# Order of transfers and small vector steps around the two expert stages of a two-layer diffusion backbone

## What was changed

Layer 0: SyncE issues ahead units 14 and 15 only when the four gathers of group 0 have landed. The five steps that work out the gates go behind the steps that release the indices, and the conversion of the overflow count goes ahead of the table's product, so that the indices are released by their own last step.

Layer 1: h2 rows are stored inside the overflow branch alone. Ahead unit 12 is issued ahead of the output weights of the mixer instead of behind the first 12 expert units. The broadcasts of scale, shift and both gates carry the latent row (4 KB per partition) and not the context row. The load of final_g waits until unit 94 of 96 has arrived. Router products of tile 0 are issued ahead of the turning of tile 1; the second norm of tile 1 ("modulated") goes ahead of the router's steps, and the gates behind the first selection.

```diff
@@ -731,11 +731,11 @@
                     to_place(16)
                     done(sp, job("table", 0))
                     sp.wait_ge(s_addr, 1)
+                    for p in range(PACKS[0]):
+                        sp.wait_ge(s_gath[p], 16)
                     to_place(14)
                     to_place(15)
                 else:
-                    done(sp, job("hT", 1, 3, 1))
-                    to_place(12)
                     done(sp, job("wo", 1, 1, 1))
                     to_place(13)
                     to_place(14)
@@ -746,7 +746,6 @@
                     to_place(18)
                     taken(sp, job("logits", 1))
                     to_place(15)
-                    rows_kept(range(2))
                 for m in range(12 + len(AHEAD_UNITS[layer]), 3 * EXPERTS):
                     to_ring(m)
 
@@ -755,6 +754,10 @@
                 sp.wait_ge(s_idx, layer + 1)
                 count = sp.value_load(fullest[0:1, 0:1], min_val=0, max_val=4 * P)
                 with sp.If(count > S):
+                    if layer == 1:
+                        for t in range(2):
+                            sp.wait_ge(s_h2, 4 + t + 1)
+                            sp.dma_start(h2_d[1][t * P:(t + 1) * P, :], A(A_H2[1] + t * D, D)).then_inc(s_h2_out, 16)
                     done(sp, job("w2", layer, GROUPS - 1, PACKS[layer] - 1, 1))
                     with sp.Fori(0, TILES[layer] * P // S - 1) as b:
                         with sp.Fori(0, GROUPS) as g:
@@ -801,6 +804,8 @@
                     load_results()
                     columns(w_in_o, split_unit(j), R_QK * h)
                     columns(w_in_o, split_unit(j + 1), D + R_QK * h)
+            done(sp, job("hT", 1, 3, 1))
+            sp.dma_start(ahead_unit(1, 12), moe_w1[1, 0, 6 * P:7 * P, :]).then_inc(s_ahead[0], 16)
             for m in range(8):
                 rows(w_out_o, split_unit(OUT_J + m), 256 * m)
             moe_stream(1, U_MOE1)
@@ -846,9 +851,9 @@
                         pool.dma_start(mod_rows_d[a, s].rearrange("(j n) -> j n", n=256),
                                        mod_rows[s:P:32, a % 2, :]).then_inc(s_stored[a % 2], 16)
 
-            def broadcast(to, a, landed):
+            def broadcast(to, a, landed, n=2 * D):
                 pool.wait_ge(s_stored[a % 2], stored_value[a])
-                src = bass.AP(mod_rows_d.tensor, a * 2 * D, [[0, P], [1, 2 * D]])
+                src = bass.AP(mod_rows_d.tensor, a * 2 * D, [[0, P], [1, n]])
                 pool.dma_start(to, src).then_inc(landed, 16)
 
             load_ada_rows(0)
@@ -920,8 +925,9 @@
                     taken(pool, job("s", 4 * HEADS - 1))
                 else:
                     done(pool, job("ro", R_HEADS - 1, 1))
-                broadcast(A(A_BCA, 2 * D), 6 * layer + 4, s_ab)
-                broadcast(A(A_BCB, 2 * D), 6 * layer + 3, s_ab)
+                n = 2 * D if layer == 0 else D
+                broadcast(A(A_BCA, n), 6 * layer + 4, s_ab, n)
+                broadcast(A(A_BCB, n), 6 * layer + 3, s_ab, n)
 
             def second_gate(layer):
                 pool.wait_ge(s_mixed, 4 if layer == 0 else 6)
@@ -934,13 +940,14 @@
                         pool.dma_start(to, bass.AP(mod_rows_d.tensor, (5 * 2 + s_) * D + c0, [[0, P], [1, n]])
                                        ).then_inc(s_gate, 16)
                 else:
-                    broadcast(gate_rows, 11, s_gate)
+                    broadcast(bc_gate[:, 0, :], 11, s_gate, D)
 
             def experts(layer):
                 nt = TILES[layer]
                 if layer == 1:
                     done(pool, job("w2", 1, 0, 0, 1))
                     second_gate(1)
+                    arrived(pool, U_MOE1 + ring_place(1, 3 * EXPERTS - 2))
                     pool.dma_start(A(A_FINAL_G, D), bass.AP(final_g.tensor, 0, [[0, P], [1, D]])).then_inc(s_fin_g, 16)
                     return
                 pool.wait_ge(s_h2_out, 64)
@@ -1051,7 +1058,7 @@
             for h in range(1, R_HEADS):
                 low_values(h)
             done(pool, job("rv", R_HEADS - 1, 3))
-            broadcast(gate_rows, 8, s_gate)
+            broadcast(bc_gate[:, 0, :], 8, s_gate, D)
             second_norm_columns(1)
             router_weights(1)
             scale_and_shift(1)
@@ -1656,17 +1663,16 @@
                         at = (4 * half + k) * P
                         turn(n, bank(n)[:, k * P:(k + 1) * P], res[:, t, at:at + P], P, k == 3)
 
-            def logits(layer, tiles):
-
-                n = job("logits", layer)
-                begin(pe, n)
-                pe.wait_ge(s_scaled, layer + 1)
-                for t in tiles:
-                    for half in range(2):
-                        taken(pe, job("rT", layer, t, half))
-                    product(n, bank(n)[:, 64 * t:64 * t + 36],
-                            [(hT[:, k, t * P:(t + 1) * P], scaled_router(layer, t // 2)[:, k, :]) for k in range(KC)],
-                            mark=t == TILES[layer] - 1)
+            def logits_of(t):
+
+                n = job("logits", 1)
+                if t == 0:
+                    begin(pe, n)
+                    pe.wait_ge(s_scaled, 2)
+                for half in range(2):
+                    taken(pe, job("rT", 1, t, half))
+                product(n, bank(n)[:, 64 * t:64 * t + 36],
+                        [(hT[:, k, t * P:(t + 1) * P], scaled_router(1, 0)[:, k, :]) for k in range(KC)], mark=t == 1)
 
             shift_logits(0)
             for i in range(8):
@@ -2005,7 +2011,7 @@
             shift_to_rows(1)
             for t in range(2):
                 turn_mixed(1, t)
-            logits(1, range(2))
+                logits_of(t)
             route(1)
             experts(1)
 
@@ -2389,6 +2395,15 @@
                     step(dve.tensor_reduce(m3, cand, AX_X, ALU.min))
                     step(tt(hot, cand, wide(m3, k), ALU.is_equal))
 
+                def gate_values():
+
+                    dve.wait_ge(s_rexp, 2 * layer + 2)
+                    step(dve.tensor_reduce(sumg, eg, AX_X, ALU.add))
+                    step(ts(den, t2, 1.0, None, ALU.add))
+                    step(tt(den, den, sumg, ALU.mult))
+                    step(dve.reciprocal(gates[:, 0, 0:nt], den))
+                    step(tt(gates[:, 1, 0:nt], gates[:, 0, 0:nt], t2, ALU.mult))
+
                 n = job("logits", layer)
                 done(dve, n)
                 taken(dve, job("bias", layer))
@@ -2419,19 +2434,13 @@
                             hot.unsqueeze(2).to_broadcast([P, nt, GROUPS, PER_GROUP]), ALU.mult))
                 step(dve.memset(none, 0.0))
                 tt(member, first, second, ALU.add).then_inc(s_members, 1)
-                modulated(layer, nt - 1)
+                if layer == 0:
+                    modulated(0, 3)
 
                 if layer == 0:
                     step(tt(valued, both,
                         const("ids").rearrange("p (k t) -> p k t", k=2)[:, :, 0:nt].unsqueeze(3).to_broadcast(
                             [P, 2, nt, EXPERTS]), ALU.mult))
-
-                dve.wait_ge(s_rexp, 2 * layer + 2)
-                step(dve.tensor_reduce(sumg, eg, AX_X, ALU.add))
-                step(ts(den, t2, 1.0, None, ALU.add))
-                step(tt(den, den, sumg, ALU.mult))
-                step(dve.reciprocal(gates[:, 0, 0:nt], den))
-                step(tt(gates[:, 1, 0:nt], gates[:, 0, 0:nt], t2, ALU.mult))
 
                 n = job("ranks", layer)
                 done(dve, n)
@@ -2453,6 +2462,7 @@
                 else:
                     step(ins)
                     selection(0)
+                    gate_values()
                     step(tt(A(A_GATED_HOT, 2, 2, EXPERTS), both,
                             gates[:, :, 0:2].unsqueeze(3).to_broadcast([P, 2, 2, EXPERTS]), ALU.mult))
                     gated_selection(0)
@@ -2462,15 +2472,19 @@
                     ALU.mult, ALU.add).then_inc(free_s[n % BANKS], 1)
 
                 if layer == 0:
+                    step(dve.tensor_copy(fullest[:, :], count))
                     n = job("table", layer)
                     done(dve, n)
                     packs = EXPERTS // PACK[layer]
                     ts(sidx[:, 0:packs], bank(n)[:, 0:packs], float(NO_ID), None, ALU.add).then_inc(free_s[n % BANKS], 1)
                     taken(dve, n)
-                    step(ts(gidx[:, 0:packs], sidx[:, 0:packs], 1, None, ALU.logical_shift_right))
-                dve.tensor_copy(fullest[:, :], count).then_inc(s_idx, 1)
+                    ts(gidx[:, 0:packs], sidx[:, 0:packs], 1, None, ALU.logical_shift_right).then_inc(s_idx, 1)
+                else:
+                    dve.tensor_copy(fullest[:, :], count).then_inc(s_idx, 1)
                 dve.wait_ge(s_idx, layer + 1)
 
+                if layer == 0:
+                    gate_values()
                 for k, hot in enumerate((first, second)):
                     step(tt(scratch[:, k], place, hot, ALU.mult))
```

(1 more changed line is left out.)

## What the kernel has to compute

```python
for layer in range(2):
    h  = modulate(rmsnorm(x, norm1_g[layer]), sh1, sc1)       # shifts, scales, gates from c, one row for x, one for ctx
    hc = modulate(rmsnorm(s_ctx, norm1_g[layer]), csh1, csc1)
    y, yc = (even_mixer, odd_mixer)[layer](h, hc, ...)        # conv + attention; retention (yc only in layer 0)
    x = x + g1 * y
    x = x + g2 * hier_moe(modulate(rmsnorm(x, norm2_g[layer]), sh2, sc2), ...)
    if layer == 0:                                            # context goes through the experts in layer 0 only
        s_ctx = s_ctx + cg1 * yc
        s_ctx = s_ctx + cg2 * hier_moe(modulate(rmsnorm(s_ctx, norm2_g[layer]), csh2, csc2), ...)
return rmsnorm(x, final_g)

def hier_moe(h, gw, gb, ew, eb, w1, w3, w2):
    # softmax over 4 groups, top 1; softmax over its 8 experts, top 2; gates = products of the two
    for gi in range(4):
        hid = silu(h @ w1[gi]) * (h @ w3[gi])                 # 8 experts x 256 hidden
        out = out + (hid * gates[gi]) @ w2[gi]
```

## Baseline

| | before |
|---|---|
| median of 3 runs | 1191.1 us |
| lowest, highest | 1188.8, 1191.76 us |
| the profiled execution: its time, its span | 1194.8 us, 1192.8 us |
| TensorE clock granted, mean | 0.927 |
| PE busy | 989.5 us (83%) |
| DVE busy | 407.2 us (34%) |
| ACT busy | 291.9 us (24%) |
| POOL busy | 130.1 us (11%) |
| DMA moved | 335.13 MB, mean 281 GB/s |

### One profiled run, no edit

One profiled execution on the slowest core, in us unless ns is written; L12 is line 12 of the kernel. 1 busy time (PEld: TensorE's weight loads), 2 busy tenths in 40 slices (PEclk: granted clock), 3 DMA queues, 4 the chain that ended last, 5 costly groups with the idle time before them and its releaser, 6 DMA issues.

```text
span 1192.8 us, 15046 instructions
## 1 busy us (share of the span) xinstructions
PE 989.5 (83%) x6294; PEld 649.9 (54%) x6294; DVE 407.2 (34%) x741; ACT 291.9 (24%) x454; POOL 130.1 (11%) x154
## 2 busy tenths in 40 slices
PE   4799999889939988678717999999999788877775
PEld 2587776444437554344305878787877664333321
DVE  2743133652550202020167453333352542221114
ACT  4521223440110202020144364343442211000101
POOL 2401113300011112000001111110220000000000
PEclk9799999999968999999968999999999788887978
DMA  9946778993188999999982433333264989999992
GB/s 338 329 119 244 267 274 304 407 382 148 44 332 306 352 418 420 419 422 420 389 294 66 146 106 106 106 106 106 106 204 152 423 345 420 421 421 421 421 421 110
DMA packets 87261, 335.13 MB, mean 281 GB/s; under 512 B 9821, under 2 KB 34905, under 8 KB 61209
## 3 DMA queue, kind: packets, MB, share of 16 engines
q1 hardware_dynamic: 77736, 312.77, 66.9%
q0 software_dynamic: 9456, 21.39, 5.5%
HBM read 329.76 MB, written 12.75 MB: 287 GB/s over the span
## 4 chain that ended last, share of the span: by engine, by line
PE 57%; DMA 30%; DVE 6%; SPq 3%; issue 2%; ACT 1%; POOL 0%; DVEq 0%; POOLq 0%; ACTq 0%
PE bank L1411 40%; DMA ring<-in_moe_w_dram 27%; PE bank L1860 5%; PE bank L1440 3%; PE bank L1417 3%; PE bank L1891 3%; DMA ring<-in_ada_w_dram 1%; PE bank L1783 1%; SPq L655 1%; PE bank L1576 1%; SPq L701 1%; DMA arena<-h_d,gidx 1%; DMA y_d<-arena,sidx 0%; DMA arena<-y_d 0%; ACT hT L1185 0%
## 5 line engine op out<-in xcount | busy, mean ns | idle before, releaser
L1860 PE MATMUL bank<-ring,arena 128*64 128x256 f32 (+1 forms) x1920 | 191.3, 429 | 66.6 <-DMA ring<-in_moe_w_dram 65.1
L1860 PEld LDWEIGHTS bank<-ring,arena 128*64 128x64 f32 (+1 forms) x1920 | 102.2, 133 | 156.1 <-DMA ring<-in_moe_w_dram 106.1
L1411 PE MATMUL bank<-ring_parts,hT_parts 128*128 128x512 f32 x352 | 128.9, 396 | 2.5 <-DVE arena_parts L2638 2.5
L1411 PE MATMUL bank<-hT_parts,ring_parts 128*128 128x512 f32 (+1 forms) x288 | 106.1, 369 | 0.0
L2130 DVE TENSOR_TENSOR ring_parts<-ring,ring_parts 128x2048 fp32r<-128x2048 f32 x38 | 85.7, 2290 | 51.2 <-ACT ring_parts L1104 51.1
L1891 PE MATMUL bank<-ring,arena 128*64 128x512 f32 (+1 forms) x448 | 85.8, 611 | 16.6 <-DMA ring<-in_moe_w_dram 15.3
L1104 ACT ACTIVATE ring_parts<-ring 128x2048 fp32r<-128x2048 f32 x44 | 82.2, 1906 | 57.6 <-DMA ring<-in_w_in_e_dram 44.8
L1411 PE MATMUL bank<-ring_parts,arena_parts 128*128 128x512 f32 x288 | 94.4, 391 | 0.0
L2500 DVE TENSOR_TENSOR arena<-bank,arena 128x512 f32<-128x512 f32 x12 | 8.2, 691 | 248.1 <-PE bank L1860 209.2
L1411 PE MATMUL bank<-bc_gate_parts,ring_parts 128*128 128x512 f32 (+1 forms) x288 | 89.0, 377 | 3.2 <-DVE hT_parts L2154 2.5
L1411 PE MATMUL bank<-arena_parts,ring_parts 128*128 128x512 f32 (+1 forms) x288 | 85.8, 365 | 0.0
(11 more groups left out here) (243 smaller groups left out, 1142.6 us busy)
## 6 DMA issues: line engine op xcount, KB each, us to landing
ring<-in_moe_w_dram SPq DMA_DIRECT2D x180, 1024.0 KB, 26.0
ring<-in_ada_w_dram SPq DMA_DIRECT2D x48, 1024.0 KB, 16.1
ring<-in_w_in_o_dram SPq DMA_DIRECT2D x24, 1024.0 KB, 7.8
ring<-in_w_in_e_dram SPq DMA_DIRECT2D x12, 1024.0 KB, 15.3
ring<-in_w_out_o_dram SPq DMA_DIRECT2D x8, 1024.0 KB, 5.9
arena<-in_moe_w_dram SPq DMA_DIRECT2D x5, 1024.0 KB, 16.8
ring<-in_w_out_e_dram SPq DMA_DIRECT2D x4, 1024.0 KB, 20.1
arena<-mod_rows_d POOLq DMA_DIRECT2D x4, 1024.0 KB, 8.8
```

The costliest lines, as they stand in the source:

```text
L1411: ins = pe.matmul(where, stationary, moving, start=(start and i == 0), stop=(last and i == len(pairs) - 1))
L1860: ins = pe.matmul(bank(n)[S * i:S * (i + 1), c:c + HIDDEN], A(A_XGT + p * D + k * P + S * i, S), moe_unit(layer, m0 + 2 * k + w)[:, HIDDEN ...
```

## Measured

The kernel now needs 0.95% less time.

| | before | after |
|---|---|---|
| median | 1189.95 us (4 runs) | 1179.65 us (4 runs) |
| lowest, highest | 1187.72, 1191.76 us | 1178.69, 1181.23 us |
| ratio, 95% interval | | 0.9905, 0.9888 to 0.9922 |
| profiled execution: span | 1192.8 us | 1178.5 us |
| TensorE clock granted, mean | 0.927 | 0.926 |

The kernel is 11 us faster by the ratio. The two traces differ by 14.3 us, since the profiled execution of before took 1194.8 us, longer than any of the four in the table. No engine works less; TensorE's busy time is the same within 1.3 us, so what went is waiting.

A forecast was written before the change was run, and what follows sets the result against it. Both expert stages were taken as bound by the weight stream at about 420 GB/s; layer 0's 4 us plus layer 1's 4.9 us (2.4 us earlier start, 2.5 us fewer bytes) made 8.9 us: 1182.5 us, range 1178.5 to 1187 us.

The forecast's parts named there:

- 1 MB less behind its restart: Layer 1, behind the stream's pause: half a gate broadcast and final_g go, 1 MB, 2.5 us.
- only TensorE's start counts, and the bytes behind the pause of the weight stream: Both expert stages: when TensorE begins and bytes queued behind count; 2 MB saved ahead of layer 1's pause gives nothing.
- the two weight units of 1 MB beside the gathers: Layer 0: with these units behind, gathers should land in 4 to 5 us; the first pack had taken 7.2 us.
- The rival, gathers bound by their own issue on GpSimd: Layer 0, weaker outcome: gathers bound by their issue leave only 1.5 us, 1185 us; no chance of its own given.
- The size of layer 0: Layer 0: 4 us in all, allowing for GpSimd's 1.3 us per gather and TensorE's 2 us per pack.
- Indices released earlier: Layer 0: gates and the count leave the path to the indices, about 1.2 us.
- Layer 1's start: Layer 1: TensorE begins some 2.4 us earlier, and the weight stream restarts so much earlier than 970.6 us.
- the earlier router start adds 0.8 us: Layer 1, ahead of selection: the router starting earlier adds 0.8 us to TensorE's earlier beginning.
- Norm and gates off the path: Layer 1, between router and selection: tile 1's norm (2.5 us) and gates (1 us), about 1.6 us hidden by the ranks' product.
- a lower clock could turn the gain: Matmul stages between the experts, over 300 us: a granted clock 4% lower costs 13 us, 1195 us; slower 0.02.

## Review

### Why the prediction held, and which of its terms were off

The prediction was 1182.5 us, 1178.5 to 1187 us, from 8.9 us of gain; measured were 1179.65 us, 0.9905 of before (11.3 us by the ratio; 9.3 to 13.3 us). The main cause of the outcome: TensorE begins its expert products earlier in both layers, 5.7 us in layer 0 and 3.7 us in layer 1, and the stream of weights that is bound by its rate of 420 GB/s moves with it; 1 MB less behind its restart gives 2.5 us more. The forecast started from 1191.1 us, while the four runs of before have a median of 1189.95 us, so the gain is the fairer comparison: 8.9 us against 11.3 us.

- That only TensorE's start counts, and the bytes behind the pause of the weight stream (the time in which it stands still, as every place is full and TensorE has not begun to read): held. With 2 MB of layer 1's transfers put back ahead of the pause the kernel took 0.9904 of before, the same as the full change; the pause took them up. With 1 MB put back behind the pause the stretch of expert products grew by 2.8 us, where 2.5 us were forecast.
- That the two weight units of 1 MB beside the gathers cost layer 0 most of its gain: held. With nothing but these units moved behind the gathers the kernel took 0.996 of before, and the first pack (128 slots for gathered rows) reached TensorE 3.6 us after its issue, not 7.2 us. The rival, gathers bound by their own issue on GpSimd, fell: they were issued 1.3 to 1.4 us apart before and after.
- The size of layer 0 was off: 4 us forecast, 5.7 us measured from the same point of the two traces. The forecast took 4 to 5 us for a gather without company; it was 3.5 us, so this part gave 3.7 us. It let TensorE's 2 us per pack hold back some of the gain, but from the first pack to the first expert product it took 7.7 us where it had taken 8.6 us. TensorE's wait for the second pack fell from 0.6 to 0.1 us, and the 24 products behind it took 4.7 us where they had taken 5.1 us, at a mean granted clock of 0.66 (355 to 360 us) against 0.60 (361 to 367 us). With the indices' 1.1 us that makes the 5.7 us.
- Indices released earlier, 1.2 us forecast: 1.1 us at the gather's issue, but only 0.6 us at the first expert product, when layer 0's vector steps were added to its new order of transfers. The turning (transposing) of the packs was 0.4 us longer then, as more of it ran at the lower clock.
- Layer 1's start, 2.4 us forecast, 3.7 us measured. The step that was mis-sized is "the earlier router start adds 0.8 us". With the router products of both tiles put back behind the turning of tile 1 (the transposing of the second 128 tokens) and nothing else, the router started 3.0 us later and the first expert product came 2.8 us later. The prediction gave no working for its 0.8 us. Before, all products ran at 1.2 GHz, 6.88 us for the two tiles. Placed right behind the turning of tile 0, those of tile 0 ran at the granted clock of 0.99, took 1.95 us and fitted into TensorE's wait: the turning of tile 1 came 3.89 us behind that of tile 0, before and after.
- Norm and gates off the path: the prediction's own figures give 1.9 us (2.5 and 1 us, less 1.6 us hidden), and with the 0.8 us they add up to 2.7 us, though it wrote 2.4 us. Measured were 1.8 us at the start of the picking of rows (24.77 to 23.01 us after the turning of tile 0, in the runs without and with them moved, the router products behind the turning of tile 1 in both), but 0.9 us at the first expert product, for the picking itself took 9.5 us instead of 8.7 us at a clock that rose no earlier: the granted clock rose within the microsecond from 954 us in the one and from 956 us in the other, in both about 28 us after that turning. In the whole kernels the picking took 8.85 us before and 9.74 us after. So in layer 1's start one term was 2 us too small and another 1 us too large, and that the sum is near is in part luck.
- That a lower clock could turn the gain: it did not, the mean granted clock was 0.927 and 0.926. The clock did take back parts of the small steps, as the points on the indices and on the norm say. The Trainium skill, page "TensorE: Matmul & The Clock Gate", section "What's actually happening", has the array at half rate by default and released by activity; the trace agrees: 0.50 while TensorE waited for the router, 1.00 once the expert products ran.

What stays open: the 1.75 us by which the traces differ between first and last expert product of layer 0 (231.1 us before, 229.35 us after). Of six other traces with the new order of transfers in layer 0, four had 229.4 to 229.9 us and two had 231.1 and 231.2 us; with one trace of before, it is not shown whether this is the change or the spread of single executions. The two halves of the 1 MB behind the pause, the gate's row and final_g, were not tried one by one. The 1.5 MB of broadcasts that the change drops ahead of this, in the mixer of layer 1, were not tried alone either; the stage that ends with the turning of tile 0 got no shorter (336.77 us before, 337.43 us after).

### What to carry to other kernels

When a prefetch stream runs into a pause because its buffers are full, bytes taken away ahead of the pause were worth nothing here, and the reader's start was worth its full length; look for the pause in the rates before counting bytes. Transfers that the reader waits for should not share the DMA engines with prefetches whose data is read much later: hold those until the first have landed. And try to place small products in TensorE's short waits ahead of a long one; here they took about half of what they took behind it.

### What the runs showed of the hardware that was not expected

- The first gather took 7.2 us from issue to TensorE beside 2 MB of direct transfers and 3.5 us without them, a factor of two for a transfer that was issued 0.7 us ahead of the others. The gathers are small: the eight of this stretch moved 2.16 MB together with two stores of 4 KB, 0.27 MB each.
- Sixteen products of 128x36 took 1.95 us for one tile and 3.60 us for the other, starting 4 us apart, at a granted clock of 0.99 and 0.50.
- An earlier start in front of a slow-clock stretch was partly given back: the picking of rows took 8.65 us when it began 24.8 us behind the turning, and 9.74 us when it began 20.0 us behind it.
